# First feed-forward stage: eight inner tiles summed with k outermost, its modulation piece by piece, and the last norm by tokens

## The chip, the cores and the metric

One core of one Trainium2 chip runs the whole program in one launch. The metric is the device time of an execution in microseconds. The engines are TensorE (PE, with its weight load PEld), VectorE (DVE), ScalarE (ACT), GpSimd (POOL) and SyncE (SP); SP and ACT issue the DMAs here.

## The reference, cut to what matters

256 tokens of width 1024 pass through two stacked networks of two layers each, in float32. Each layer of the first has a half-step feed-forward block, a mixer and a second half-step feed-forward block. The change touches the very first block and the very last norm:

```python
mod = (cond @ ada_w[l] + ada_b[l]).reshape(B, 9, D)[:, None]        # cond = silu(c), one row
u = modulate(rmsnorm(h, norm_ffn1[l]), mod[:, :, 0], mod[:, :, 1])  # x * (1 + scale) + shift
h = h + 0.5 * (1.0 + mod[:, :, 2]) * swiglu(u, ffn1_wg[l], ffn1_wu[l], ffn1_wd[l])
...
return rms_norm(x, final_norm_g)
```

`swiglu(u, wg, wu, wd)` is `(silu(u @ wg) * (u @ wu)) @ wd`, with an inner width of 2816.

## The kernel before, in words

Activations lie transposed, 8 tiles `k` (or `d`) of 128 channels by 256 tokens. A feed-forward stage has 22 inner tiles `n` of 128 channels. A product is made of three fp32r matmuls (`mm3`, L685): every weight tile and every activation is split into a high part and a low rest (high x high, high x low, low x high).

**Weights.** All weights stand in one DRAM stream of fills of up to 1 MB (`Stream`, L104), in the order of use. SP loads fill after fill into a ring of three slots (L2192); fill n waits until fill n-3 has been split. A fill holds two grains of eight 128x128 tiles. For each grain ACT writes `high` (L1180) and DVE writes `low` (L1621) into a ring of four grain buffers, so grain n waits until TensorE has read grain n-4. In the first stage fill n holds the eight k tiles of gate tile n and the eight of up tile n.

**Modulation.** Scale, shift and gates are products of one row with 1024x1024 matrices. They are not done on TensorE: 240 pieces of 128x1024 come in by DMA, and DVE multiplies each with `cond` and sums along the row ("dot", L1603). After eight pieces of a job a column `mods` of 8 values per partition is made (L1609). The first 16 pieces are the scale (0 to 7) and the shift (8 to 15) of the first norm. Fourteen of them come as pairs, five pairs issued by ACT (L1556, L1562), two by SP (L2180) ahead of the weights; the last two are issued by SP behind fill 0, and fill 2 waits until they have landed. Later pieces are issued by ACT and summed by DVE at a set rate per grain (`RATE_IN` 0.36, `RATE_OUT` 0.48, `AdaTurn` L390).

**The first stage.** TensorE turns x (L1092), ACT copies it to `h`, ACT squares, TensorE sums the squares with a matrix of ones, ACT takes log and exp to get 1/rms (`rs`). DVE makes `gcol` = (scale + 1) * gain when all eight pieces of the scale are in, then tile by tile `tmp` = h * gcol * rs (L1642), ACT adds the shift and writes the high part of `u` (L1218), DVE its low part (L1675). Meanwhile TensorE runs 75 matmuls whose result nobody reads (`IDLE_FIRST`, L673). Then `ffn` (L790) goes tile by tile: for each n all eight k of gate, then of up, 48 matmuls.

**The end.** The last stage is a norm. DVE adds the residual into `h` (L1712), ACT squares (L1234), GpSimd sums the squares of d 0 to 6 (L2099), TensorE sums over channels, ACT makes `rs`, DVE scales eight tiles (L1642), TensorE turns them back (L1108), DVE and ACT copy the four halves out of PSUM, SP stores them (L2201).

## Time and profile before

| | us |
|---|---|
| median of three runs | 2042.57 |
| lowest and highest | 2035.29, 2044.64 |
| the profiled execution's own time | 2043.53 |
| its span | 2041.7 |
| TensorE busy in the span | 1964.3 (96%) |
| VectorE busy | 1472.4 (72%) |
| ScalarE busy | 1040.1 (51%) |
| GpSimd busy | 119.3 (6%) |
| moved by DMA | 466.41 MB, 228 GB/s on average |

The span runs from the first to the last instruction of the profile; the execution's own time is 1.8 us longer. The granted clock of TensorE is given as a share of 2.4 GHz: 1.00 is 2.4 GHz, 0.50 is 1.2 GHz.

### The profile page before, as it was taken

How to read it: one execution, taken by the hardware profiler on the slowest of the kernel's cores; microseconds unless marked ns; L12 is line 12 of the kernel's file. 1: busy time of each engine (PE TensorE's matmuls, PEld its weight loads, DVE VectorE, ACT ScalarE, POOL GpSimd, SP SyncE). 2: the span in 40 equal slices, each digit the busy share in tenths (PEclk: the TensorE clock that was granted, in tenths of full speed). 3: DMA queues.
4: the chain of work that ended last, by engine and by line, in shares of the span. 5: the costliest groups of instructions: out<-in, count | busy, mean ns of one | idle time of the engine just before them, and what ended most of it. 6: DMA issues, size and time to landing. Idle time of an engine off the chain costs nothing.

```text
span 2041.7 us, 38306 instructions
## 1 busy us (share of the span) xinstructions
PE 1964.3 (96%) x16103; PEld 1916.9 (94%) x16103; DVE 1472.4 (72%) x2251; ACT 1040.1 (51%) x1613; POOL 119.3 (6%) x113
## 2 busy tenths in 40 slices
PE   5999999999999999999999989998999899999998
PEld 5999989989999999999899989998999899999998
DVE  6777786877677777868777757778767777776554
ACT  4454556455545454563654455464554455545553
POOL 0000002200000000021000010001000100010000
PEclk9999999999999999999999999999999999999999
DMA  8778565557786776755577756466678665544552
GB/s 336 292 263 289 207 239 178 196 211 269 263 300 219 261 285 225 259 187 198 211 279 262 284 176 210 172 226 230 216 262 288 224 207 195 200 161 161 196 196 104
DMA packets 83852, 466.41 MB, mean 228 GB/s; under 512 B 9440, under 2 KB 9568, under 8 KB 44512
## 3 DMA queue, kind: packets, MB, share of 16 engines
q1 hardware_dynamic: 47472, 330.78, 45.3%
q10 hardware_dynamic: 36208, 133.18, 18.2%
q8 instruction: 126, 2.06, 0.4%
q14 instruction: 46, 0.38, 0.0%
HBM read 462.88 MB, written 1.05 MB: 227 GB/s over the span
## 4 chain that ended last, share of the span: by engine, by line
PE 83%; DVE 9%; ACT 4%; issue 1%; DMA 1%; POOL 1%; SPq 0%; ACTq 0%; DVEq 0%
PE bank L683 82%; DVE low L1621 3%; DVE ada_ring L1603 1%; DMA ring<-stream 1%; ACT high L1180 1%; DVE u_split L1675 1%; DVE tmp L1642 1%; PE bank L968 1%; ACT u_split L1218 0%; POOL region L2129 0%; ACT rs L1201 0%; DVE region L2010 0%; ACT rs L1204 0%; DVE xa L1745 0%; ACT L1284 0%
## 5 line engine op out<-in xcount | busy, mean ns | idle before, releaser
L683 PE MATMUL bank<-u_split,high 128*128 128x256 f32 x6464 | 1132.3, 280 | 19.5 <-DVE low L1621 10.1
L1621 DVE TENSOR_TENSOR low<-ring,high 128x1024 fp32r<-128x1024 f32 x616 | 753.6, 1233 | 371.8 <-issue 229.7
L683 PEld LDWEIGHTS bank<-u_split,high 128*128 128x128 f32 x6464 | 981.0, 188 | 29.9 <-DVE low L1621 10.9
L683 PE MATMUL bank<-u_split,low 128*128 128x256 f32 x3232 | 897.4, 278 | 0.0
L1180 ACT ACTIVATE high<-ring 128x1024 fp32r<-128x1024 f32 x616 | 618.7, 1046 | 99.9 <-PE bank L683 86.0
L683 PEld LDWEIGHTS bank<-u_split,low 128*128 128x128 f32 x3232 | 607.5, 188 | 0.4
L683 PE MATMUL bank<-hid,high 128*128 128x256 f32 x2112 | 363.8, 278 | 0.7 <-DVE low L1621 0.7
L683 PEld LDWEIGHTS bank<-hid,high 128*128 128x128 f32 x2112 | 319.2, 188 | 0.9 <-DVE low L1621 0.9
L1603 DVE SCALAR_TENSOR_TENSOR ada_ring<-ada_ring,cond 128x1024 f32<-128x1024 f32 x242 | 300.3, 1241 | 0.0
L683 PE MATMUL bank<-hid,low 128*128 128x256 f32 x1056 | 293.1, 278 | 0.0
L683 PEld LDWEIGHTS bank<-hid,low 128*128 128x128 f32 x1056 | 199.6, 189 | 0.0
L1246 ACT ACTIVATE sil<-bank 128x256 f32<-128x256 f32 x132 | 51.1, 387 | 249.9 <-PE bank L683 249.8
L1252 ACT ACTIVATE hid<-sil 128x256 fp32r<-128x256 f32 x132 | 55.5, 420 | 96.3 <-DVE sil L1724 96.3
L2099 POOL TENSOR_TENSOR tmp<-tmp 128x256 f32<-128x256 f32 x36 | 26.6, 740 | 1197.2 <-ACT tmp L1234 1197.2
L1234 ACT ACTIVATE tmp<-h 128x256 f32<-128x256 f32 x48 | 20.1, 419 | 139.6 <-DVE h L1712 139.6
L683 PE MATMUL bank<-region 128*128 128x256 f32 (+2 forms) x312 | 71.1, 354 | 4.9 <-DVE xa L1745 4.0
L683 PE MATMUL bank<-high,u_split 128*128 128x256 f32 (+1 forms) x384 | 69.2, 280 | 2.5 <-ACT region L1284 2.5
L683 PEld LDWEIGHTS bank<-region 128*128 128x128 f32 (+1 forms) x312 | 54.2, 191 | 13.8 <-DVE xa L1745 4.8
L1642 DVE SCALAR_TENSOR_TENSOR tmp<-h,gcol,rs 128x256 f32<-128x256 f32 x88 | 41.7, 490 | 31.5 <-ACT rs L1204 31.4
L683 PEld LDWEIGHTS bank<-high,u_split 128*128 128x128 f32 x384 | 59.2, 188 | 2.9 <-ACT region L1284 1.6
L683 PE MATMUL bank<-merged,high 128*128 128x256 f32 x256 | 49.6, 298 | 9.1 <-DVE merged L2065 8.1
L1724 DVE TENSOR_TENSOR sil<-sil,bank 128x256 f32<-128x256 f32 x132 | 54.7, 414 | 4.8 <-ACT sil L1246 4.8
(193 smaller groups left out, 1837.7 us busy)
## 6 DMA issues: line engine op xcount, KB each, us to landing
ring<-stream SPq DMA_DIRECT2D x302, 1024.0 KB, 5.6
ada_ring<-ada ACTq DMA_DIRECT2D x240, 512.0 KB, 4.4
region<-ada ACTq DMA_DIRECT2D x5, 1024.0 KB, 12.1
ring<-stream SPq DMA_DIRECT2D x4, 640.0 KB, 4.5
region<-ada SPq DMA_DIRECT2D x2, 1024.0 KB, 20.2
region<-na_bias ACTq DMA_DIRECT2D x2, 1024.0 KB, 5.9
ring<-stream SPq DMA_DIRECT2D x4, 512.0 KB, 4.4
cst<-const SPq DMA_DIRECT2D x1, 1600.0 KB, 11.7
```

The lines of the kernel that those rows point to most:

```text
L683: return pe.e.matmul(out, lhs, rhs, start=start, stop=stop, skip_group_check=True)
L968: t = pe.e.transpose(b[:, k * T + a * P:k * T + (a + 1) * P], m.S[p][:, a * T + k * P:a * T + (k + 1) * P], m.c2("ident"))
L1180: act.e.activation(hi, src, ACT.Copy).then_inc(*act.done(("high", n)))
L1234: act.e.activation(m.squares[:, square_slot(d), :], m.hv[:, d, :], ACT.Square) \
L1246: act.e.activation(g, m.banks[act.bank("hid", f, n)][:, 0:T], ACT.Silu).then_inc(*act.done(("silu", f, n)))
L1252: act.e.activation(m.hid[0][:, n, :], g, ACT.Copy).then_inc(*act.done(("hid_high", f, n)))
L1603: dve.e.scalar_tensor_tensor(out=w, in0=w, scalar=1.0, in1=m.cond[:, block * D:(block + 1) * D], op0=ALU.mult, op1=ALU.mult, accum_out=m.s ...
L1621: dve.e.tensor_tensor(lo, src, hi.bitcast(F32), ALU.subtract).then_inc(*dve.done(("low", n)))
L1642: dve.e.scalar_tensor_tensor(out=out, in0=m.hv[:, d, :], scalar=gain[:, d:d + 1], in1=m.rs[:, 0:T], op0=ALU.mult, op1=ALU.mult).then_inc(* ...
L1675: dve.e.scalar_tensor_tensor(out=m.ul[:, e, :], in0=m.normed[:, e % 4, :], scalar=m.mod(shift)[:, e:e + 1], in1=m.uh[:, e, :].bitcast(F32) ...
L1724: dve.e.tensor_tensor(g, g, m.banks[dve.bank("hid", f, n)][:, T:2 * T], ALU.mult) \
L2099: pool.e.tensor_tensor(total, total, m.squares[:, square_slot(d), :], ALU.add) \
```

## The change

1. The first eight fills now hold, for one k each, the k-th tiles of gate and up of inner tiles 0 to 7 (16 tiles, two grains). TensorE runs those eight tiles with k outermost, each in a PSUM bank of its own (`ffn_first`), and starts step k as soon as `u` tile k is there. Tiles 8 to 21 stay as they were.
2. The pieces come as pairs of scale piece k and shift piece k. Pair 0 is issued by ACT, pairs 1 to 7 by SP, one behind each of fills 0 to 6. DVE makes one column of `gcol` for each k; GpSimd adds the bias of the shift and multiplies by `rs`; ACT scales by `gcol` and adds the shift.
3. The squares of x are summed by tokens, one half on ACT and one on DVE, and spread over the channels by a product of ones with a diagonal matrix. The 75 unread matmuls are gone.
4. ACT and DVE split the grains of tiles 8, 9 and 10 (16 to 20) between the eight activations of the first tiles, by a short table. No piece is loaded until tile 8; the rate in the first down phase is 0.74.
5. In the last norm ACT scales `h` by the gain as soon as a tile is there, TensorE turns tiles 0 to 5 inside the last down phase and 6 and 7 after it. The sum of squares gives one value per token, and `rs` is multiplied in as the halves leave PSUM.

```diff
+TOGETHER = 8
...
-        for n in range(FT):
+        if f == 0:
+            for k in range(KT):
+                row = self.fill_of(*[(what, layer, k, 1, col + P * n, P) for n in range(TOGETHER)
+                                     for what, col in ((gate, 0), (up, up_col))])
+                for half in range(2):
+                    self.part(row, ("first", k, half), half * GRAIN, TILES, P)
+        for n in range(TOGETHER if f == 0 else 0, FT):
...
+RATE_OUT_FIRST = 0.74
...
+    if key[:2] == ("down", 0):
+        return RATE_OUT_FIRST
...
+    return 18 if t < 3 else 19 if t < 5 else 20 if t < 7 else 21
...
+def first_two(m, dram, j):
+    return m.first_two(j), dram["ada1"][0:2, j * P:(j + 1) * P, :].rearrange("i p n -> p i n")
...
+    def start():
+        pe.wait_ge(("ones",), ("x",), ("ident",))
+        for d in range(0, KT, 2):
+            b = banks.open(4 + d // 2, "x", d // 2)
+            for i in range(2):
+                for a in range(TT):
+                    t = pe.e.transpose(b[:, i * T + a * P:i * T + (a + 1) * P], m.x[:, a, (d + i) * P:(d + i + 1) * P],
+                                       m.c1("ident"))
+            t.then_inc(*pe.done(("x_full", d // 2)))
+        b = banks.open(0, "norm", STAGES[0])
+        for a in range(TT):
+            pe.wait_ge(("diag", a))
+            t = mm(b[:, a * P:(a + 1) * P], m.ones[:, :], m.diag[:, a, :], True, True)
+        t.then_inc(*pe.done(("square_read", STAGES[0], KT - 1)))
...
+    def ffn_first(s):
+        for k in range(KT):
+            pe.wait_ge(("u", s, k))
+            u = m.uh[:, k, :], m.ul[:, k, :]
+            for half in range(2):
+                r, g = grain("first", k, half)
+                for j in range(4):
+                    n = 4 * half + j
+                    b = banks.open(n, "hid", 0, n) if k == 0 else m.banks[n]
+                    for i in range(2):
+                        t = mm3(b[:, i * T:(i + 1) * T], [x[:, 2 * j + i, :] for x in g], u, k == 0 and i == 0, k == KT - 1)
+                    points = ([("read", r)] if j == 3 else []) + ([("full", "hid", 0, n)] if k == KT - 1 else [])
+                    if points:
+                        t.then_inc(*pe.done(*points))
...
+            if s == STAGES[-2] and k == FT // 2 and d >= 2:
+                turn(d - 2)
...
+    def turn(d):
+        g, j = divmod(d, 4)
+        pe.wait_ge(("gained_out", d), ("c2",))
+        for a in range(TT):
+            b = banks.open(TT * g + a, "y", a, g) if j == 0 else m.banks[TT * g + a]
+            t = pe.e.transpose(b[:, j * P:(j + 1) * P], m.x_f[:, d, a * P:(a + 1) * P], m.c2("ident"))
+            if j == 3:
+                t.then_inc(*pe.done(("y_full", a, g)))
+    def finish(s):
+        turn(KT - 2)
+        b = banks.open(4, "norm", s)
+        pe.wait_ge(("square_sum", s, KT - 2))
+        for a in range(TT):
+            mm(b[:, 2 * a:2 * a + 2], m.squares[:, 0, a * P:(a + 1) * P], m.ones[:, 0:2], a == 0, False)
+        pe.wait_ge(("square", s, KT - 1))
+        for a in range(TT):
+            t = mm(b[:, 2 * a:2 * a + 2], m.squares[:, square_slot(KT - 1), a * P:(a + 1) * P], m.ones[:, 0:2], False, True)
+        t.then_inc(*pe.done(("square_read", s, KT - 1)))
+        turn(KT - 1)
...
+    def start(s):
+        def take(d):
+            act.wait_ge(("x_full", d // 2))
+            act.e.activation(m.h[:, d * T:(d + 2) * T], m.banks[act.bank("x", d // 2)], ACT.Copy) \
+                .then_inc(*act.done(("out", "x", d // 2), ("x_in", d // 2)))
+        act.e.dma_start(*first_two(m, dram, 0)) \
+            .then_inc(*act.done(("ada_in", 0), ("ada_in", KT), sem="first0", n=16))
+        act.e.preload_act_table_set(SILU)
+        act.wait_ge(("c", 0), ("eps",), ("ones",))
+        act.e.activation(m.cond[:, 0:D], m.cond[:, 0:D], ACT.Silu).then_inc(*act.done(("cond", 0)))
+        act.e.preload_act_table_set(LOG_EXP)
+        act.wait_ge(("x",))
+        act.e.activation(m.tmp[:, 512:512 + D], m.x[:, 0, :], ACT.Square, accum_out=m.tokens[:, 0:1]) \
+            .then_inc(*act.done(("token_square", 0)))
+        for d in (0, 2):
+            take(d)
+        split(1)
+        act.wait_ge(("square_read", s, KT - 1))
+        act.e.activation(m.rs[:, 0:T], m.banks[act.bank("norm", s)][:, 0:T], ACT.Ln, scale=1.0 / D, bias=m.eps[:, 0:1]) \
+            .then_inc(*act.done(("out", "norm", s), ("mean_log", s)))
+        act.wait_ge(("mean_log", s))
+        act.e.activation(m.rs[:, 0:T], m.rs[:, 0:T], ACT.Exp, scale=-0.5).then_inc(*act.done(("rs", s)))
+        for j in range(KT):
+            split(2 * j + 2)
+            act.wait_ge(("gcol_first", j), ("x_in", j // 2))
+            act.e.activation(m.fulls[:, j, :], m.hv[:, j, :], ACT.Identity, scale=m.gcol[:, j:j + 1]) \
+                .then_inc(*act.done(("gained", j)))
+            act.wait_ge(("normed_first", j))
+            act.e.activation(m.uh[:, j, :], m.fulls[:, j, :], ACT.Identity, bias=m.mod(("a", 0))[:, j:j + 1]) \
+                .then_inc(*act.done(("u_high", s, j)))
+            if j == 0:
+                for d in (4, 6):
+                    take(d)
...
+            if follows == STAGES[-1]:
+                act.wait_ge(("params",), ("hid_low", f, FT - 1))
+                act.e.activation(m.x_f[:, d, :], m.hv[:, d, :], ACT.Identity, scale=m.pc("out")[:, d:d + 1]) \
+                    .then_inc(*act.done(("gained_out", d)))
...
+    last = STAGES[-1]
+    act.wait_ge(("square_read", last, KT - 1))
+    sums = m.banks[act.bank("norm", last)][:, 0:2 * TT].rearrange("p (a n) -> p a n", n=2)[:, :, 0]
+    act.e.activation(m.token_rs[:, :], sums, ACT.Ln, scale=1.0 / D, bias=m.eps[:, 0:1]).then_inc(*act.done(("mean_log", last)))
+    act.wait_ge(("mean_log", last))
+    act.e.activation(m.token_rs[:, :], m.token_rs[:, :], ACT.Exp, scale=-0.5).then_inc(*act.done(("rs", last)))
+    act.wait_ge(("rs", last))
     for a in range(TT):
-        act.wait_ge(("y_full", a, 1))
-        act.e.activation(m.x[:, a, 512:1024], m.banks[act.bank("y", a, 1)], ACT.Copy) \
-            .then_inc(*act.done(("out", "y", a, 1), ("y_out", a, 1)))
+        act.wait_ge(("y_full", a, 0))
+        act.e.activation(m.y[:, a, 0:512], m.banks[act.bank("y", a, 0)], ACT.Identity, scale=m.token_rs[:, a:a + 1]) \
+            .then_inc(*act.done(("y_out", a, 0)))
...
+    def low_of(s, d, shift):
+        src = m.fulls[:, d, :] if s == STAGES[0] else m.normed[:, d % 4, :]
+        dve.wait_ge(("u_high", s, d))
+        dve.e.scalar_tensor_tensor(out=m.ul[:, d, :], in0=src, scalar=m.mod(shift)[:, d:d + 1],
+                                   in1=m.uh[:, d, :].bitcast(F32), op0=ALU.add, op1=ALU.subtract) \
+            .then_inc(*dve.done(("u", s, d)))
+    def start(s):
+        for j in range(KT):
+            dot(j)
+            dve.wait_ge(("ada", j), ("bias1",))
+            dve.e.scalar_tensor_tensor(out=m.gcol[:, j:j + 1], in0=m.sums[:, j:j + 1], scalar=m.bias1[:, j:j + 1],
+                                       in1=m.pa(s[1], "nf1")[:, j:j + 1], op0=ALU.add, op1=ALU.mult) \
+                .then_inc(*dve.done(("gcol_first", j)))
+            dot(KT + j)
+            if j == 0:
+                dve.wait_ge(("x",))
+                dve.e.scalar_tensor_tensor(out=m.tmp[:, 512 + D:512 + 2 * D], in0=m.x[:, 1, :], scalar=1.0, in1=m.x[:, 1, :],
+                                           op0=ALU.mult, op1=ALU.mult, accum_out=m.tokens[:, 1:2]) \
+                    .then_inc(*dve.done(("token_square", 1)))
+                dve.wait_ge(("ident",), ("token_square", 0), ("token_square", 1))
+                for a in range(TT):
+                    dve.e.tensor_scalar(m.diag[:, a, :], m.c1("ident"), m.tokens[:, a:a + 1], None, ALU.mult) \
+                        .then_inc(*dve.done(("diag", a)))
+            split(2 * j + 2)
+            low_of(s, j, ("a", 0))
...
+            together = f == 0 and t <= TOGETHER
+            if together:
+                split(first + wanted_first(t))
+            elif t < FT:
                 split(first + 2 * t + 3)
...
+    dve.wait_ge(("rs", STAGES[-1]))
     for a in range(TT):
-        dve.wait_ge(("y_full", a, 0))
-        copy(m.x[:, a, 0:512], m.banks[dve.bank("y", a, 0)], ("out", "y", a, 0), ("y_out", a, 0))
+        dve.wait_ge(("y_full", a, 1))
+        dve.e.tensor_scalar(m.y[:, a, 512:1024], m.banks[dve.bank("y", a, 1)], m.token_rs[:, a:a + 1], None, ALU.mult) \
+            .then_inc(*dve.done(("y_out", a, 1)))
 
 
...
+    def start(s):
+        pool.wait_ge(("params",))
+        pool.e.tensor_scalar(m.bias1[:, :], m.pc("bias", 0, KT), 1.0, None, ALU.add).then_inc(*pool.done(("bias1",)))
+        for j in range(KT):
+            n = KT + j
+            pool.wait_ge(("ada", n))
+            pool.e.tensor_tensor(m.mods[:, n:n + 1], m.sums[:, n:n + 1], m.pc("bias", n, 1), ALU.add) \
+                .then_inc(*pool.done(("shift_first", j)))
+            pool.wait_ge(("gained", j), ("rs", s))
+            pool.e.tensor_tensor(m.fulls[:, j, :], m.fulls[:, j, :], m.rs[:, 0:T], ALU.mult) \
+                .then_inc(*pool.done(("normed_first", j)))
...
+    sp.e.dma_start(m.par[:, :], dram["params"]).then_inc(*sp.done(("params",), sem="params", n=16))
     sp.e.dma_start(m.x, dram["x"].rearrange("(a p) n -> p a n", p=P)).then_inc(*sp.done(("x",), sem="x", n=16))
-    sp.e.dma_start(m.par[:, :], dram["params"]).then_inc(*sp.done(("params",), sem="params", n=16))
-    for i in (3, 5):
-        sp.e.dma_start(*first_pair(m, dram, i)) \
-            .then_inc(*sp.done(("ada_in", 2 * i), ("ada_in", 2 * i + 1), sem=f"first{i}", n=16))
     for n, f in enumerate(STREAM.fills):
-        if n == 1:
-            for i in range(FIRST - 2, FIRST):
-                sp.e.dma_start(m.ada_piece(i), first_piece(dram, i)) \
-                    .then_inc(*sp.done(("ada_in", i), sem=f"first{i - FIRST // 2 + 1}", n=16))
-        if n == 2:
-            sp.wait_ge(("ada_in", FIRST - 1))
+        if n == TOGETHER + 2:
             sp.e.dma_start(m.cond[:, D:2 * D], dram["cond"][:, D:2 * D]).then_inc(*sp.done(("c", 1), sem="cb", n=16))
         if n >= SLOTS:
             sp.wait_ge(*STREAM.read_out[n - SLOTS])
         sp.e.dma_start(m.slot_whole(n), f.source(dram)).then_inc(*sp.done(("fill", n), sem=f"fill{n % SLOTS}", n=16))
-        if n == 8:
+        if n < KT - 1:
+            sp.e.dma_start(*first_two(m, dram, n + 1)) \
+                .then_inc(*sp.done(("ada_in", n + 1), ("ada_in", KT + n + 1), sem=f"first{n + 1}", n=16))
+        if n == TOGETHER + 4:
```

How the change moves instructions, without times. VectorE at the start of the program, before (`region<-region,cond` and `ada_ring<-ada_ring,cond` are dots, `low` is a grain's rest):

```order
L1603 SCALAR_TENSOR_TENSOR region,sums<-region,cond 128x1024 x8
L1609 TENSOR_TENSOR mods<-sums,par 128x8
L1603 SCALAR_TENSOR_TENSOR region,sums<-region,cond 128x1024 x6
L1621 TENSOR_TENSOR low<-ring,high 128x1024 x2
L1659 SCALAR_TENSOR_TENSOR gcol<-mods,par 128x8
L1642 SCALAR_TENSOR_TENSOR tmp<-h,gcol,rs 128x256 x2
L1603 SCALAR_TENSOR_TENSOR ada_ring,sums<-ada_ring,cond 128x1024 x2
```

And in the changed program, as far as the first tile of `u`:

```order
L1703 SCALAR_TENSOR_TENSOR region,sums<-region,cond 128x1024
L1763 SCALAR_TENSOR_TENSOR gcol<-sums,bias_72,par 128x1
L1703 SCALAR_TENSOR_TENSOR region,sums<-region,cond 128x1024
L1769 SCALAR_TENSOR_TENSOR tmp,tokens<-region 128x1024
L1774 TENSOR_SCALAR tmp<-cst,tokens 128x128 x2
L1728 TENSOR_TENSOR low<-ring,high 128x1024 x2
L1755 SCALAR_TENSOR_TENSOR u_split<-full,mods,u_split 128x256
```

Two dots instead of sixteen stand ahead of the first `u` tile; each further k repeats dot, `gcol`, dot, two `low`, `u_split`.

SyncE's DMAs at the start, before:

```order
L2175 DMA cond<-cond 128x1024
L2176 DMA cst<-const 128x128
L2177 DMA region<-x 128x2x1024
L2178 DMA par<-params 128x514
L2180 DMA region<-ada 128x2x1024 x2
L2192 DMA ring<-stream 128x2048
```

And in the changed program:

```order
L2316 DMA cond<-cond 128x1024
L2317 DMA cst<-const 128x128
L2318 DMA par<-params 128x514
L2319 DMA region<-x 128x2x1024
L2325 DMA ring<-stream 128x2048
L2327 DMA region<-ada 128x2x1024
```

Fill 0 moves ahead of all pairs but the one of ACT, and then fills and pairs alternate. TensorE at the very end of the changed program (the rows ahead are the last products of the down phase):

```order
L704 MATMUL bank<-hid,low 128x256
L883 MATMUL bank<-cst,region 128x128 x2
L704 MATMUL bank<-ones,tmp 128x2 x4
L883 MATMUL bank<-cst,region 128x128 x2
```

Four of the sixteen turns are left behind the last product; the other twelve stand inside the down phase in pairs.

## Rows read from the trace of the kernel before

**Rows 1.** Timeline of TensorE, first 42 us: start us, length us, instruction, idle before.
```profile
13.74 3.65 PE L1092 MATMUL bank<-cst,region 128*128 128x128 f32 x16 [13.74 <-DMA region<-x]
19.80 6.30 PE L683 MATMUL bank<-tmp,ones 128*128 128x256 f32 x16 [2.42 <-ACT tmp L1197]
30.59 11.31 PE L683 MATMUL bank<-high 128*128 128x256 f32 x75 [4.48 <-ACT high L1180]
41.74 0.40 PE L683 MATMUL bank<-u_split,high 128*128 128x256 f32 x2
```
**Rows 2.** Chain that ended last, first 50 us: start us, length us, what.
```profile
4.03 25.43 DMA ring<-stream
```
**Rows 3.** Windows of TensorE: stretch, length, busy (matmuls), granted clock, DMA share, GB/s.
```profile
28.00:29.00 1.00, 0.00 (x0) 0.74 0.95 389
30.50:35.00 4.50, 4.41 (x20) 0.50 0.96 365
35.00:36.00 1.00, 1.00 (x10) 0.85 0.93 324
41.70:85.30 43.60, 43.60 (x387) 1.00 0.75 279
```
**Rows 4.** Timeline of the last 12 us, all engines.
```profile
2030.50 0.48 DVE L1712 SCALAR_TENSOR_TENSOR h<-bank,mods,h 128x256 f32<-128x256 f32 x1 [7.00 <-PE bank L683]
2031.02 0.42 ACT L1234 ACTIVATE tmp<-h 128x256 f32<-128x256 f32 x1 [7.07 <-DVE h L1712]
2031.48 0.70 PE L683 MATMUL bank<-tmp,ones 128*128 128x256 f32 x2 [0.59 <-ACT tmp L1234]
2032.22 0.47 ACT L1201 ACTIVATE rs<-bank,eps 128x256 f32<-128x256 f32 x1 [0.79 <-PE bank L683]
...
2033.18 3.25 DVE L1642 SCALAR_TENSOR_TENSOR h<-h,par,rs 128x256 f32<-128x256 f32 x8 [2.20 <-ACT rs L1204]
2033.72 4.95 PE L1108 MATMUL bank<-cst,h 128*128 128x128 f32 x16 [1.53 <-DVE h L1642]
...
2037.12 2.58 SPq L2201 DMA_DIRECT2D out<-region  x4
...
2038.71 0.60 ACT L1584 ACTIVATE region<-bank 128x512 f32<-128x512 f32 x1 [1.11 <-PE bank L1108]
```
**Rows 5.** Windows from the start: stretch, busy of PE, PEld, DVE, ACT, POOL, clock, DMA share, GB/s.
```profile
0.00:11.50 11.50, 0.00 (x0) 0.00 (x0) 2.38 (x4) 2.34 (x2) 1.33 (x7) 1.00 0.81 299
0.00:14.10 14.10, 0.36 (x2) 0.39 (x3) 3.13 (x5) 2.34 (x2) 1.33 (x7) 1.00 0.85 318
0.00:29.46 29.46, 9.95 (x32) 8.05 (x32) 14.97 (x26) 9.02 (x15) 1.33 (x7) 0.98 0.94 367
```
**Rows 6.** DMA view of 1985.5 to 1988 us, where SyncE's queue alone moves data.
```profile
DMA packets 117, 0.96 MB, mean 383 GB/s; under 512 B 0, under 2 KB 0, under 8 KB 0
```
**Rows 7.** Timeline of VectorE, first 40 us.
```profile
8.48 1.22 DVE L1603 SCALAR_TENSOR_TENSOR region<-region,cond 128x1024 f32<-128x1024 f32 x1 [8.48 <-DMA region<-ada]
...
9.63 1.22 DVE L1603 SCALAR_TENSOR_TENSOR region<-region,cond 128x1024 f32<-128x1024 f32 x1
...
23.39 0.17 DVE L1609 TENSOR_TENSOR mods<-sums,par 128x8 f32<-128x8 f32 x1
...
31.14 2.35 DVE L1621 TENSOR_TENSOR low<-ring,high 128x1024 fp32r<-128x1024 f32 x2
...
37.64 0.48 DVE L1675 SCALAR_TENSOR_TENSOR u_split<-tmp,mods,u_split 128x256 fp32r<-128x256 f32 x1 [0.58 <-ACT u_split L1218]
```
**Rows 8.** Timeline of ScalarE, first 32 us.
```profile
6.09 1.06 ACT L1560 ACTIVATE cond<-cond 128x1024 f32<-128x1024 f32 x1 [3.05 <-DMA cond<-cond]
...
29.48 2.01 ACT L1180 ACTIVATE high<-ring 128x1024 fp32r<-128x1024 f32 x2 [5.44 <-DMA ring<-stream]
```
**Rows 9.** GpSimd's operations on 128x256: group, count, busy us, mean ns, idle before.
```profile
L2099 POOL TENSOR_TENSOR tmp<-tmp 128x256 f32<-128x256 f32 x36 | 26.6, 740 | 1197.2 <-ACT tmp L1234 1197.2
```
**Rows 10.** Waits of TensorE over the whole span: us in total, times, longest.
```profile
PE bank L683 <- DVE low L1621: 17.4, 18, 2.9
```

150 lines of the change are left out of this document (63 added, 87 removed).

## The prediction

> **What bounds the kernel now.** The page says that TensorE is busy 96% of the span, so time can only be won where it has no real products. I read its timeline first, at both ends. At the start [rows 1] it turns x from 13.74 us, sums squares until 19.80 + 6.30 = 26.10, runs 75 unread matmuls from 30.59, and begins the first real product at 41.74. The chain [rows 2] shows why: the first fill of weights, queued behind the pieces, lands 4.03 + 25.43 = 29.46 us after the start, and the dots, `gcol` and `u` come behind. Then the windows [rows 3]: from 41.7 to 85.3 TensorE has no gap. These are the 8 x 48 = 384 matmuls of tiles 0 to 7, so one takes 43.6 / 384 = 0.1135 us and a tile 5.45. A k step of the change is also 48 matmuls (8 tiles, gate and up, 3 each). The end is the timeline's last 12 us [rows 4]: from the last residual add at 2030.50 to the span's end at 2041.7 it takes 11.2 us, one engine after another.
>
> The windows also give the clock [rows 3]. It is 0.74 on average between 28 and 29 us, so it fell from 2.4 to 1.2 GHz at about 28.5, 2.4 us after TensorE had stopped. The 0.85 between 35 and 36 puts its return at 35.3, 4.7 us after work began at 30.59. At the low level 20 matmuls took 4.41 us, 0.22 each.
>
> **The start, first step.** Named transfers are the program's shapes. Before, 10.29 MB stood up to and with fill 0 on both queues, and 367 GB/s x 29.46 us = 10.81 MB had moved when it landed [rows 5]: 0.52 MB more, in flight. In the changed program x has 2.95 MB up to and with it (`cond` 0.52, `ident` 0.07, parameters 0.26, pair 0 on ACT's queue 1.05, x 1.05), fill 0 has 4.00. With 0.52 added that is 3.47 and 4.52 MB, which had moved by 11.5 us (299 x 11.5 = 3.44) and 14.1 us (318 x 14.1 = 4.48) [rows 5]. From there SP's queue alone feeds the chip, 2.1 MB a step; where it was alone it moved 383 GB/s, the edges of a fill included [rows 6], so a step's data take 5.5 us at most.
>
> The path to the first `u` tile, from these:
> - VectorE: dot 0 at 8.48, as before, 1.15 from one dot to the next [rows 7]; both and `gcol` are done by 11. Square of half of x 11.5 to 12.7, two diagonals by 13.4 (not seen; between 0.17 for 128x8 and 0.48 for 128x256 each [rows 7]).
> - TensorE: 16 turns, 3.65 us [rows 1], 11.5 to 15.2. Two products with the diagonals, by 15.75 (0.23, a turn, to 0.35, half of the 0.70 [rows 4]).
> - ScalarE: `cond` is ready at 7.15 [rows 8]. Square 11.5 to 12.6, two copies at 0.60 [rows 4], `high` of grain 0 14.1 to 15.1 (1.0 each [rows 8]). Log and exp at most 0.47 each [rows 4], 16.8. `high` of grain 1 17.85, gain 0.42, GpSimd's product 0.74 [rows 9], shift 0.42, VectorE's rest 0.48 [rows 7], with hand-offs: `u` tile 0 is whole at 20.1.
>
> So real products begin at 20.1 instead of 41.74. The least known here is the landing of x; no better than before (13.7) would cost 2.2.
>
> **The eight steps.** TensorE stands from 15.75 to 20.1, longer than the 2.4 us after which the clock fell, so I let step 0 run low for 4.7 us: 21 matmuls at 0.22, 27 at 0.1135, 7.8 us, end at 27.9. Of the later steps VectorE is the nearest rival engine: two dots 2.44, `gcol` 0.17, two `low` 2.35, rest 0.48 [rows 7], together 5.44 against TensorE's 5.45. It starts at 20.1, so `u` tile 7 is there at 20.1 + 7 x 5.44 = 58.2, ahead of step 7's begin at 27.9 + 6 x 5.45 = 60.6. ScalarE's relay for a step (`high`, gain, GpSimd, shift, rest: 1.05 + 0.42 + 0.74 + 0.42 + 0.48 and hand-offs, some 3.5 us behind the read that frees the grain) fits into 5.45. Fill 7 lands at 14.1 + 7 x 5.5 = 52.6, in time. TensorE ends tile 7 at 27.9 + 7 x 5.45 = 66.0, before at 85.3: **19.3 us earlier**.
>
> Hand-over, counted from the end of tile 7: grain 17 is freed by step 6 at -5.45, its `high` done at -4.4; a table load of 1.28 (ScalarE's 2.34 busy us before 11.5 [rows 5] less the 1.06 of `cond` [rows 8]) puts the first silu at -3.1. A tile passes silu, product and `high` in 3 x 0.42 = 1.25 (one activation of 128x256 [rows 4], the product taken as one), a tile with a grain ahead of it in 3.0 (`high` 1.0 and `low` 1.17 more, less an overlap of 0.4). The table puts grains 18 to 20 ahead of tiles 2, 4 and 6, so tile 7 is through at -3.1 + 5 x 1.25 + 3 x 3.0 = 12.2, grain 21's `high` behind the silu of tile 8 at 13.6, its `low` at 14.8. TensorE wants it for the second half of tile 10, at 2.5 x 5.45 = 13.6. It comes about 1 us late; the bounds are 0 and one `high` plus one `low`, 2.2. I take 1.0, which leaves **18.3**.
>
> **The tail.** Gone from the path are eight scalings, 3.25 us [rows 4], and most of the 16 turns. New from the add at 2030.50: add and square 0.98 [rows 4], four matmuls of two columns 0.5 (not seen: 0.06 to the old 0.74 between square and log), log and exp on two columns 0.55 (0.2 to 0.94, the full width), two 128x512 evictions on each engine 1.35 [rows 4]. From the last eviction (38.71 + 0.60 = 2039.31) to the end it took 2.4 before; the four issues now stand closer, I add 0.4. Sum 6.2 against 11.2: 5.0 won. Against it stand twelve turns inside the last down phase, where TensorE has no gap: 12 x 0.228 [rows 1] = 2.7 (3.7 at the tail's 4.95 / 16). ScalarE's eight extra activations hide in its idle time (7.07 us ahead of the last square). Net **2.3** (1 to 3).
>
> **Costed at nothing.** The 16 dots of the first down phase (10 before): 22 `low`, 16 dots, 8 adds at 1.22, 1.22 and 0.48 are 50 us in 60 us of products. By the program's rates the pieces then stand at 41 of the 40 that the next norm needs (42 before), so no norm has to wait. But all later dots stand about a piece later, and many change place with a `low`. TensorE waited for `low` 18 times, 17.4 us in all [rows 10], and one exchange moves a `low` by 1.22 either way; I take 0, with 3 on each side.
>
> **Sum.** 2043.5 (own time) - 18.3 - 2.3 = 2022.9. The median shown lies 1 us below that execution: **2022**.
>
> **A rule against this change.** The rows give one slow step of eight. The Trainium skill, "TensorE: Matmul & The Clock Gate", section on HAM oscillation, warns of just this loop: where each k tile waits for its transfer the clock is throttled again every time, and it advises to run all of k for a tile before waiting. By it the other seven steps would also lose 2.3 each, 16 us, on top of the waits. It hangs on the waits being long; that is the slower case below.
>
> **Rivals.**
> - *No slow step*: transposes and diagonals keep the clock up. Step 0 takes 5.45, VectorE's 58.2 then decides, tile 7 ends at 63.7: 2020.6. For it: the mean clock of 0.98 over the first 29.46 us [rows 5] has room for the fall at 28.5 alone, none in the 2.42 us ahead of 19.80 [rows 1]. Against it: the stop here is 4.3 us long.
> - *The relay binds*: with every hand-off VectorE needs 7.0 us a step. `u` tile 7 comes at 20.1 + 7 x 7.0 = 69.1, tile 7 ends at 74.6, 8.6 later: 2031. For it: VectorE's 5.44 has no slack; against it: its own operations overlap by 0.07 each.
> - *Slower*: SP's queue alone cannot feed both streams, so TensorE waits in every step and its clock falls each time. At half the rate a step's data take 10.2 us, `u` tile 7 comes at 20.1 + 71.4, the step takes 7.8, end 99.3, 14 us after the old 85.3: 2043.5 + 14 + 1.0 - 2.3 = 2056. It decides from 8.5 us a step, some 245 GB/s. Against it: 383 GB/s [rows 6].
> - *The mixers take it back*: the exchanged dots cost 8 us: 2031.
> - *It does not start early*: a transfer or wait not seen here holds `u` tile 0 until near 40 us: 2039.
>
> **Numbers.** Forecast 0.62 (its own range 2017 to 2027), no slow step 0.10, relay 0.13, mixers 0.08, no early start 0.03, slower 0.04. Half a per cent, 10 us, is about what a measurement of this kernel can tell. Faster by more: forecast, no slow step, relay and three quarters of the mixers' case, 0.91; within: 0.05; slower: 0.04. Range 2014 to 2032: below, no slow step, no late grain, the mixers' 3 and the scatter of runs; above, relay and mixers.
>
> **What would show it.** First real product near 20 us, `u` tiles not later than TensorE asks, granted clock 0.50 for some 5 us in step 0 only, tile 8 beginning near 66, at the end some 6 us behind the last add. Wrong if gaps stand between the k steps, if the clock falls more than once, or if the time between tile 8 and the last down phase is not that of before.

## The result, and the profile after

The changed kernel takes 2033.0 us (median of 20 runs; the kernel before has 2044.87 in 20 runs beside it, 2.3 us above the 2042.57 from which the prediction counted). The ratio of the means is 0.9953 with an interval of 0.9935 to 0.9971: 9.6 us less (5.9 to 13.3), just within the half per cent that the prediction took for what a measurement can tell; the median is 1 us above the upper end of its range. One run of the changed kernel, of 2059.09 us, is left out of the ratio as a slow one. The profiled execution took 2031.49 us, span 2029.5 (before 2043.53 and 2041.7). So something like half of the 20.6 us of the sum (18.3 + 2.3) came out. Where is the rest?

First the start, in the windows of the changed kernel (columns as in [rows 5]):

```profile
16.00:18.00 2.00, 0.00 (x0) 0.00 (x0) 1.17 (x2) 1.60 (x3) 0.33 (x1) 0.94 0.98 408
18.00:20.00 2.00, 0.00 (x0) 0.00 (x0) 0.84 (x2) 0.93 (x3) 1.03 (x1) 0.50 1.02 412
22.00:24.00 2.00, 2.00 (x12) 2.00 (x11) 2.00 (x4) 0.83 (x2) 1.28 (x2) 0.50 0.96 393
24.00:26.00 2.00, 2.00 (x17) 2.00 (x17) 0.91 (x1) 0.46 (x2) 1.50 (x1) 0.85 1.07 430
26.00:28.00 2.00, 2.00 (x20) 2.00 (x19) 1.88 (x5) 1.01 (x3) 0.00 (x0) 1.00 1.02 422
34.00:66.00 32.00, 28.48 (x239) 27.49 (x238) 25.46 (x41) 14.30 (x21) 13.93 (x10) 1.00 0.73 275
```

TensorE stands from 15.3 to 20.15 us, its clock falls before 18 and is back near 24.6, once, as the prediction had it. But from 34 to 66 us it is busy only 28.48 of 32 us, and the granted clock is 1.00 all the while, so it waits. The view of its waits says for whom, here from 20 to 84 us (six times; 4.9 us of it is the first u; the other five are gaps between k steps, the prediction's own sign of being wrong):

```profile
PE bank L704 <- DVE u_split L1755: 8.4, 6, 4.9
```

Now one k step, three timelines of the changed kernel from 45 to 52 us, VectorE, ScalarE and GpSimd:

```profile
45.49 0.48 DVE L1755 SCALAR_TENSOR_TENSOR u_split<-full,mods,u_split 128x256 fp32r<-128x256 f32 x1 [1.17 <-ACT u_split L1321]
45.89 1.22 DVE L1703 SCALAR_TENSOR_TENSOR region<-region,cond 128x1024 f32<-128x1024 f32 x1
47.29 1.22 DVE L1703 SCALAR_TENSOR_TENSOR region<-region,cond 128x1024 f32<-128x1024 f32 x1
48.44 2.36 DVE L1728 TENSOR_TENSOR low<-ring,high 128x1024 fp32r<-128x1024 f32 x2
51.96 0.49 DVE L1755 SCALAR_TENSOR_TENSOR u_split<-full,mods,u_split 128x256 fp32r<-128x256 f32 x1 [1.17 <-ACT u_split L1321]
...
47.41 0.51 ACT L1318 ACTIVATE full<-h,gcol 128x256 f32<-128x256 f32 x1
51.42 0.51 ACT L1321 ACTIVATE u_split<-full,mods 128x256 fp32r<-128x256 f32 x1 [3.50 <-POOL full L2228]
...
48.60 1.11 POOL L2225 TENSOR_TENSOR mods<-sums,par 128x1 f32<-128x1 f32 x1 [3.69 <-DVE region L1703]
49.66 1.73 POOL L2228 TENSOR_TENSOR full<-full,rs 128x256 f32<-128x256 f32 x1
```

Read it as a circle. u is whole at 45.97, VectorE does its dots until 48.52, GpSimd adds one column (1.11 us), multiplies (1.73, against the 0.74 of [rows 9]), ScalarE shifts until 51.93, VectorE's rest follows at 51.96: 6.47 us a step instead of 5.45. ScalarE stands 3.50 us for GpSimd, VectorE 1.17 for ScalarE. GpSimd's add ends at 49.71, about when the first of the two `low` (48.44 + 1.18) does, and its product 0.59 us behind the second (50.80): it looks as though it moved only where no `low` ran. Tile 7 ends at 71.2 us, not at the 66.0 of the forecast (85.3 before).

The end, in the changed kernel's timeline, which answers to [rows 4]:

```profile
2022.14 0.48 DVE L1832 SCALAR_TENSOR_TENSOR h<-bank,mods,h 128x256 f32<-128x256 f32 x1 [7.25 <-PE bank L704]
2022.66 0.42 ACT L1336 ACTIVATE tmp<-h 128x256 f32<-128x256 f32 x1 [6.92 <-DVE h L1832]
2023.13 0.61 PE L704 MATMUL bank<-ones,tmp 128*128 128x2 f32 x4 [0.46 <-ACT tmp L1336]
2023.78 0.26 ACT L1682 ACTIVATE token_rs<-bank,eps 128x2 f32<-128x2 f32 x1 [0.30 <-PE bank L704]
2024.07 0.20 ACT L1684 ACTIVATE token_rs<-token_rs 128x2 f32<-128x2 f32 x1
2024.31 1.41 DVE L2210 TENSOR_SCALAR region<-bank,token_rs 128x512 f32<-128x512 f32 x2 [1.68 <-ACT token_rs L1684]
2025.07 1.81 SPq L2337 DMA_DIRECT2D out<-region  x4
```

From the last add to the end it takes 2029.5 - 2022.14 = 7.4 us, against 11.2 before and 6.2 in the prediction. To the end of the evictions it takes 3.6 (3.4 were costed); the last one ends at 2025.72, and from there to the end it takes 3.8 (2.4 + 0.4 were given).

**Two paces.** One more thing has to be known before times are compared. Two windows of 20 us, without a wait of TensorE and at the full clock, of the changed kernel, and then of a second profile of the same kernel (run e4, below):

```profile
620.00:640.00 20.00, 20.00 (x178) 20.00 (x178) 12.91 (x19) 10.39 (x15) 0.00 (x0) 1.00 0.75 274
1060.00:1080.00 20.00, 20.00 (x172) 20.00 (x171) 13.82 (x21) 8.92 (x15) 0.00 (x0) 1.00 0.73 258
```

```profile
620.00:640.00 20.00, 20.00 (x172) 20.00 (x172) 14.26 (x20) 9.53 (x15) 0.00 (x0) 1.00 0.68 256
1060.00:1080.00 20.00, 20.00 (x179) 20.00 (x178) 14.03 (x20) 10.40 (x15) 0.00 (x0) 1.00 0.73 261
```

TensorE gets through 178 or through 172 matmuls. By the start times of the records one follows the other after 113.3 or after 117.8 ns, and a pace holds until the stream is disturbed, at times by no more than 20 ns (kernel before, at 1134.7 us). At the slower one a whole FFN stage (1584 matmuls) takes 7 us more. So below a span is also given **free of the paces**: the intervals between 111.5 and 119.5 ns (or the same multiple of it, where records are missing) are added up, and what they are above 113.33 ns each is taken off.

| kernel | span | slow pace | free of it |
|---|---|---|---|
| before / again (e9) | 2041.7 / 2050.5 | 16.7 / 27.7 | 2025.0 / 2022.8 |
| changed / again (e4) / again (e16) | 2029.5 / 2031.4 / 2038.1 | 18.5 / 20.6 / 26.3 | 2011.0 / 2010.8 / 2011.8 |
| e1 lows last | 2037.8 | 16.9 | 2020.9 |
| e2 add on VectorE | 2031.2 | 22.9 | 2008.3 |
| e3 dots ahead | 2025.2 | 14.7 | 2010.5 |
| e5 clock kept | 2051.4 | 40.1 | 2011.3 |
| e6 rs first | 2037.6 | 33.8 | 2003.8 |
| e7 / e14 rs first, early pieces | 2032.7 / 2023.2 | 31.3 / 17.6 | 2001.4 / 2005.6 |
| e10 old tail | 2029.1 | 18.7 | 2010.4 |
| e11 rate | 2027.0 | 16.4 | 2010.6 |
| e13 early pieces alone | 2025.5 | 18.9 | 2006.6 |
| e8 / e12 / e15, clock kept too | 2035.7 / 2022.8 / 2039.6 | 28.4 / 15.2 / 30.3 | 2007.3 / 2007.6 / 2009.3 |

Profiles of one kernel then differ by 2.2, 1.0 and 4.2 us (before, changed, e7 and e14) where the spans differ by 8.8, 8.6 and 9.5: good for differences of 5 us, not of 2. By the means of these rows the change is worth 2023.9 - 2011.2 = 12.7 us, inside the timed 5.9 to 13.3.

One thing the table does not take off. Behind tile 7 and before the end the granted clock falls to 0.50 another four to eight times in each of these profiles, as in the changed kernel from 885 to 888 us, where TensorE gets through 16 matmuls in 3 us. What the products in these later stretches take above 113.33 ns adds up to 11.3 and 11.2 us in the two profiles of before, to 7.7, 11.1 and 6.0 in the three of the changed kernel, to 9.0 in e14 and 4.8 in e7. Between e7 and e14 that is as much as their 4.2; between the profiles of the changed kernel, which agree without it, it is not, so it can't simply be taken off. By the means of these sums up to 3 us of the 12.7 may be this.

### The profile page after: what moved, and what is told of

The parts are those of the page before. It is cut to its first block, busy times and chain, and to the rows that moved or that the text cites. A ratio compares the mean times of both kernels' runs of the same rounds, so it can differ in the third digit from the quotient of the medians.

```text
span 2029.5 us, 38168 instructions
## 1 busy us (share of the span) xinstructions
PE 1947.2 (96%) x16020; PEld 1901.1 (94%) x16020; DVE 1469.0 (72%) x2244; ACT 1041.2 (51%) x1623; POOL 140.3 (7%) x130
## 4 chain that ended last, share of the span: by engine, by line
PE 72%; DVE 12%; ACT 4%; issue 2%; POOL 1%; DVEq 0%; ACTq 0%
PE bank L704 71%; DVE low L1728 4%; DVE ada_ring L1703 2%; ACT high L1246 1%; DVE tmp L1749 1%; DVE u_split L1755 1%; PE bank L1047 1%; DVE region L1887 0%; ACT u_split L1284 0%; DVE region L2133 0%; POOL region L2269 0%; DVE region L2184 0%; ACT rs L1267 0%; ACT rs L1270 0%; DVE region L1697 0%
## 5 line engine op out<-in xcount | busy, mean ns | idle before, releaser
L704 PE MATMUL bank<-u_split,high 128*128 128x256 f32 x6464 | 1137.5, 281 | 26.3 <-DVE u_split L1755 17.4
L704 PEld LDWEIGHTS bank<-u_split,high 128*128 128x128 f32 x6464 | 982.8, 188 | 37.9 <-DVE u_split L1755 18.9
L1336 ACT ACTIVATE tmp<-h 128x256 f32<-128x256 f32 x48 | 20.1, 418 | 145.7 <-DVE h L1832 145.7
L704 PE MATMUL bank<-high,u_split 128*128 128x256 f32 (+1 forms) x384 | 68.4, 279 | 2.1 <-DVE low L1728 2.1
L1853 DVE TENSOR_TENSOR hid<-sil,hid 128x256 fp32r<-128x256 f32 x132 | 55.5, 420 | 6.8 <-ACT hid L1361 6.8
L704 PE MATMUL bank<-merged,high 128*128 128x256 f32 x256 | 48.0, 292 | 11.8 <-DVE merged L2188 8.3
## 6 DMA issues: line engine op xcount, KB each, us to landing
region<-ada SPq DMA_DIRECT2D x6, 1024.0 KB, 12.7
```

Of the source, the lines that this page charges most:

```text
L704: return pe.e.matmul(out, lhs, rhs, start=start, stop=stop, skip_group_check=True)
L1336: act.e.activation(m.squares[:, square_slot(d), :], m.hv[:, d, :], ACT.Square) \
L1853: dve.e.tensor_tensor(m.hid[1][:, n, :], g, m.hid[0][:, n, :].bitcast(F32), ALU.subtract) \
```

## The experiments

Theory A: GpSimd's two operations stand in the chain of every step, and GpSimd and VectorE keep each other from working. Rivals: B, they are that long by themselves there; C, VectorE's own load is the bound; M, the moved dots cost the mixers; H, the order of the grains and pieces costs the hand-over. P stands for the two paces as the cause of the scatter.

**e1: VectorE's `low` behind its rest of u**, so that it stands still while GpSimd works.

```diff
-            split(2 * j + 2)
             low_of(s, j, ("a", 0))
+            split(2 * j + 2)
```

> VectorE takes its two `low` of a step behind its rest of u instead of ahead of it, so it stands still while GpSimd adds and multiplies; nothing else differs. Theory A (GpSimd's two operations are in the chain of every k step, and each is held while VectorE runs a `low`): the 128x1 add falls from 1.11 to some 0.2 us, the product from 1.72 to some 0.75, and a step becomes dots 2.62 + add 0.2 + product 0.75 + shift 0.5 + rest 0.48 + hand-offs 0.4 + two `low` 2.35 = 7.3 us, so tile 7 ends near 20 + 7 x 7.3 + 5.45 = 76.5 (70.9 in the changed kernel). Theory B (the two operations are that long by themselves there): 1.1 and 1.7 stay, a step takes 9.1 us, tile 7 ends near 89. If the steps did not hang on this relay at all, the period would stay at 6.47.

GpSimd's groups between 26 and 76 us, and the same view of the changed kernel (26 to 70 us):

```profile
L2228 POOL TENSOR_TENSOR full<-full,rs 128x256 f32<-128x256 f32 x6 | 4.4, 733 | 0.0
L2225 POOL TENSOR_TENSOR mods<-sums,par 128x1 f32<-128x1 f32 x6 | 1.1, 190 | 35.7 <-DVE region L1703 29.8 <-DVE ada_ring L1703 6.0
```

```profile
L2228 POOL TENSOR_TENSOR full<-full,rs 128x256 f32<-128x256 f32 x6 | 10.3, 1724 | 0.0
L2225 POOL TENSOR_TENSOR mods<-sums,par 128x1 f32<-128x1 f32 x6 | 6.6, 1106 | 22.1 <-DVE region L1703 18.4 <-DVE ada_ring L1703 3.7
```

The same twelve operations take 733 and 190 ns instead of 1724 and 1106. B falls. The step grows to 6.83 us (7.3 expected), tile 7 ends at 74.2 (76.5 expected).

**e2: the shift's add on VectorE.**

```diff
             dot(KT + j)
+            dve.wait_ge(("ada", KT + j))
+            dve.e.tensor_tensor(m.mods[:, n:n + 1], m.sums[:, n:n + 1], ...) \
...
-            pool.e.tensor_tensor(m.mods[:, n:n + 1], m.sums[:, n:n + 1], ...) \
```

> The 128x1 add of the shift's bias moves from GpSimd to VectorE, behind its second dot (one more operation of some 0.17 us there). Theory A (GpSimd held by `low`): the product is asked for at the end of the dots, waits for the first `low` to end and runs between the two, so it shows some 1.7 us from its start or starts late, but ends 0.9 earlier in the step than now; the period falls from 6.47 to between 5.6 and 5.9 us, tile 7 ends near 20 + 7 x 5.75 + 5.45 = 66. Theory B (long by itself): the product takes 1.7 wherever VectorE stands, period 5.6 to 5.7. Theory C (the period is VectorE's own busy time with its gaps, not the relay): the period grows by 0.17, to 6.6.

VectorE and GpSimd in one step:

```profile
41.92 0.71 DVE L1769 TENSOR_TENSOR mods<-sums,par 128x1 f32<-128x1 f32 x1
42.55 2.35 DVE L1728 TENSOR_TENSOR low<-ring,high 128x1024 fp32r<-128x1024 f32 x2
...
41.87 0.75 POOL L2228 TENSOR_TENSOR full<-full,rs 128x256 f32<-128x256 f32 x1 [4.00 <-ACT full L1318]
```

Here GpSimd came first, by 0.05 us, and is not held; now VectorE's add of one column takes 0.71 us, until GpSimd's product ends (0.16 in the first four steps, where it ran alone). Most steps take 5.8 to 6.0 us, one 6.7, tile 7 ends at 68.4 (66 expected): between A and C, since VectorE pays what GpSimd is spared.

**e3: the dots of the next k ahead of the rest of u.**

```diff
-            split(2 * j + 2)
-            low_of(s, j, ("a", 0))
+            split(2 * j + 2)
+            column(j + 1)
+            low_of(s, j, ("a", 0))
```

(`column(j)` is the two dots and `gcol` of j; k = 0 and k = 1 stand apart.)

> VectorE takes the two dots and `gcol` of the next k ahead of its rest of u of this k, so the relay over ScalarE and GpSimd has a whole step to come back; GpSimd's add and product stay. If the relay's length alone makes the period (A and B), VectorE has no more idle time and the period falls to its busy time, 5.45 us, tile 7 ends near 20.5 + 7 x 5.45 + 5.45 = 64 to 66. If GpSimd's operations, when they run, hold VectorE in turn (A in its strict form: only one of the two works at a time), the period is 5.45 + 0.2 + 0.75 = 6.2 to 6.4 us, tile 7 ends near 69 to 71, and VectorE's operations look longer by what GpSimd took.

```profile
40.28 2.35 DVE L1728 TENSOR_TENSOR low<-ring,high 128x1024 fp32r<-128x1024 f32 x2
42.55 1.76 DVE L1703 SCALAR_TENSOR_TENSOR region<-region,cond 128x1024 f32<-128x1024 f32 x1
...
41.84 1.38 POOL L2237 TENSOR_TENSOR full<-full,rs 128x256 f32<-128x256 f32 x1 [1.44 <-ACT full L1318]
```

GpSimd's product waits for the second `low` and then runs; VectorE's dot, ready at 42.55, takes 1.76 us instead of 1.22, the 0.54 that the product still needs. VectorE has no idle time left, a step takes 5.75 to 5.86 us: with the relay hidden, the bound is VectorE's 5.45 plus what GpSimd takes from it. Both halves of A are seen here, each engine held by the other. The 6.2 of its strict form did not come: the one-column add takes 0.37 us in these steps, most of it beside VectorE's rest of u. Tile 7 ends at 68.8, yet nothing of the win reaches the end: behind it VectorE stands 7.71 us for a piece that ScalarE issued at 85.69, and the `low` behind that dot is late:

```profile
94.83 1.23 DVE L1703 SCALAR_TENSOR_TENSOR ada_ring<-ada_ring,cond 128x1024 f32<-128x1024 f32 x1 [7.71 <-DMA ada_ring<-ada]
```

**e4, e9, e16: the changed kernel and the kernel before once more** (no edit).

> The changed kernel, once more, with a profile. Theory P (TensorE's stream runs at one of two paces, 113 or 118 ns a matmul, whatever the kernel, and keeps it until a wait breaks the stream): k period 6.47 +- 0.05, tile 7 ending at 70.9 +- 0.3 and tail 7.4 +- 0.2 as before, but the stretches at the slow pace lie in other stages than 990 to 1180 us, and the span differs by some microseconds for that reason alone. Rival (the slow pace from 990 us on is the change's, by where the dots now stand): the same stage is slow again.

> The kernel before, once more, with a profile. Theory P (the scatter of the times is the two paces of TensorE, 113.3 and 117.8 ns from one matmul to the next): with what the slow matmuls took over 113.3 ns taken off, the span of before is 2041.7 - 16.7 = 2025.0 us, and this run gives the same within 0.5, whatever its own time is; the changed kernel gives 2029.5 - 18.5 = 2011.0 and 2031.4 - 20.6 = 2010.9 in its two profiles, so the change is worth 14.0 us free of the paces. Rival (the scatter has other causes): the two differ by some microseconds.

> The changed kernel timed beside them on the same chip: 0.994 to 0.996 of the kernel before, as at first.

e4 has the same period (6.47), tile 7 at 71.3 (70.9 expected), and its slow stretches elsewhere, as the windows above show: P holds for the changed kernel within 1 us. For the kernel before it missed its half microsecond: 2.2 between the two profiles, so waits scatter too. e16, timed: 0.9948 (0.9925 to 0.9971).

**e5: the clock kept.** The changed kernel with 28 unread matmuls behind the products with the diagonals.

> TensorE runs 28 unread matmuls between the products with the diagonals and the first real product, so its clock should not fall (granted 1.00 from 16 to 30 us instead of 0.50 between 18 and 24). Theory A (the relay over ScalarE and GpSimd sets the steps): step 0 ends near 25.6 instead of 27.8, but u tile 1 still comes near 26.1 and the period stays 6.47, so tile 7 still ends at 70.9 +- 0.5: the slow step of the forecast, 2.3 us there, is worth nothing here. If TensorE's own pace set the start, tile 7 would end 2.3 us earlier, at 68.6.

```profile
18.00:20.00 2.00, 0.94 (x8) 0.73 (x7) 0.84 (x2) 0.62 (x2) 1.34 (x1) 1.00 1.01 408
22.00:24.00 2.00, 2.00 (x20) 2.00 (x20) 2.00 (x3) 1.14 (x2) 0.97 (x1) 1.00 0.95 389
```

The clock stays at 1.00, and tile 7 ends at 71.3 all the same: as expected, the slow step costs nothing while u is what TensorE waits for.

**e6, e7, e14: GpSimd out of the steps.** It multiplies x by rs without waiting for the steps' dots and `gcol`; ScalarE adds the column and applies scale and bias at once, to u high and to the full u. e7 and e14 also issue pieces 16 to 18 right behind the last dot of the start and use the table `18 + t // 2`.

```diff
-            pool.wait_ge(("gained", j), ("rs", s))
-            pool.e.tensor_tensor(m.fulls[:, j, :], m.fulls[:, j, :], m.rs[:, 0:T], ALU.mult) \
+            pool.wait_ge(("x_in", j // 2), ("rs", s))
+            pool.e.tensor_tensor(m.fulls[:, j, :], m.hv[:, j, :], m.rs[:, 0:T], ALU.mult) \
...
+            act.e.activation(m.uh[:, j, :], m.fulls[:, j, :], ACT.Identity, scale=m.gcol[:, j:j + 1],
+                             bias=m.mod(("a", 0))[:, j:j + 1]).then_inc(*act.done(("u_high", s, j)))
```

> GpSimd multiplies x by rs ahead of the loop (it needs neither dot nor `gcol`), its add moves to ScalarE, which makes u high and the full u with scale and bias in two activations, and VectorE subtracts them: no operation of GpSimd is left in the chain of a step. Theory A: a step's relay is 0.2 + 0.5 + 0.5 behind the second dot, hidden under the two `low` (2.35), VectorE has no idle time, the period falls from 6.47 to 5.45 to 5.6 us and tile 7 ends near 19.6 + 7.8 + 7 x 5.45 = 65.6, the 66.0 of the forecast. If transfers or ScalarE were the next bound, the period would stay over 5.8. Hand-over: the pieces 16 to 18 are still issued behind the silu of tile 8, among three fills; as in the run with the dots ahead I expect 3 to 5 us of wait there, in which most of the 5.3 us won at tile 7 are lost again, so the time stays within 3 us of the changed kernel's.

> As the run before, but ScalarE issues pieces 16 to 18 as soon as the last dot of the start has read their slots, ahead of tile 0's silu, and the table puts one grain ahead of every second tile (18 + t // 2). Theory (the win at tile 7 is lost because VectorE waits for pieces issued too late, and `low` stands behind those dots): the waits of TensorE between tile 7 and 110 us fall from several us to under 1.0 in all, and the whole win of 5.3 us is still there at 130 us (grain 32's `low` 5 to 7 us earlier than in the changed kernel). Rival (TensorE waits for the fills themselves): the waits stay.

> The version without GpSimd in the steps and with the early pieces, now timed. Its profile put tile 7 at 65.5 and, free of the paces, its span 9.6 us under the changed kernel's and some 22.5 under the mean of the two profiles of before. If the accounting of the paces holds, the ratio to the kernel before is 0.987 to 0.991 and it lies 7 to 10 us under the changed kernel timed beside it; if TensorE's slow pace takes the gain back, it is within 4 us of it.

VectorE in a step of e14, and TensorE's waits there from 20 to 110 us:

```profile
45.73 2.35 DVE L1738 TENSOR_TENSOR low<-ring,high 128x1024 fp32r<-128x1024 f32 x2
48.00 0.42 DVE L1765 TENSOR_TENSOR u_split<-full,u_split 128x256 fp32r<-128x256 f32 x1
```

```profile
PE bank L704 <- DVE u_split L1765: 4.5, 1, 4.5
PE bank L704 <- DVE low L1738: 1.5, 1, 1.5
```

The rest of u follows the `low` with no idle time, u comes every 5.15 us, TensorE waits for it only once, before the first product, and tile 7 ends at 66.5, 65.6 and 66.2 us in the three profiles: the 66.0 of the forecast, with the same slow step. The transfers keep up, so their rival falls. The hand-over's 1.5 to 1.7 us stay, late pieces or not: e6 had expected 3 to 5, in which its gain would be lost again, and e7 under 1.0; both missed. Timed, e14 is at 0.9926 (0.9899 to 0.9953), 4.5 us under e16 beside it, where 0.987 to 0.991 and 7 to 10 us had been expected. The intervals of the two overlap: that e14 beats the kernel before is shown by the timing; that it beats the changed kernel rests on the traces, on the 5 us at tile 7 and on the accounting, whose scatter is nearly as large.

**e8, e12, e15: with the clock kept as well.** e8 takes u of k = 0 ahead of the second grain, e12 the rest of u between the two `low`, e15 changes nothing else.

> All of it: rs ahead of the loop, pieces 16 to 18 early, the new table, 28 unread matmuls that keep the clock, and u of k = 0 ahead of the second grain's `high` and `low`. Theory A: first real product near 18.7, step 0 at full clock, tile 7 ends near 18.7 + 8 x 5.45 = 62.3 (70.9 in the changed kernel), hand-over loses under 1 us, so 8 to 9.5 us less than the changed kernel: 2024 +- 4 (the scatter of the two paces), about 0.990 of the kernel before. If the low clock or the relay were not what held the start, the gain over the changed kernel stays below 5 us.

> rs ahead of the loop, pieces 16 to 18 early, the new table, the 28 unread matmuls, and VectorE's rest of u between its two `low`. Theory A: first real product at 19.8 as in the run with the early pieces, step 0 at full clock, u tile 1 at 25.2 instead of 26.4, so tile 7 ends 2 us earlier, near 63.5 (65.5 there; 71.1 in the changed kernel). Free of the paces that is some 11 us under the changed kernel, 2000 us of span, 25 under the kernel before: a ratio of 0.987 to 0.990 with the paces as they fall.

> As e14, with the 28 unread matmuls that keep the clock. u tile 1 came at 26.4 there and step 0 ended at 27.6 at the low clock; at the full clock it would end at 25.3, so that TensorE waits for u tile 1 instead: tile 7 at 64.7, some 0.9 earlier, no difference that can be timed.

All three miss: tile 7 at 68.0, 68.0 and 69.2 (62.3, 63.5 and 64.7 expected), times 0.9916 (0.9882 to 0.9950), 0.9937 (0.9911 to 0.9964) and 0.9928 (0.9902 to 0.9954). In e8 and e15 step 0 ended at 25.1 and 26.1 us, and TensorE then stood 3.13 and 1.95 us for u of k = 1, because GpSimd's products of the other k stood against VectorE's work there, as this `low` of e8 shows (1.75 instead of 1.22) and the four products beside it (1.6 us each):

```profile
24.37 1.75 DVE L1744 TENSOR_TENSOR low<-ring,high 128x1024 fp32r<-128x1024 f32 x1
...
20.30 6.40 POOL L2246 TENSOR_TENSOR full<-h,rs 128x256 f32<-128x256 f32 x4 [0.45 <-ACT h L1299]
```

And the clock that was kept fell now, in step 1. Windows of e15:

```profile
26.00:28.00 2.00, 0.08 (x1) 0.00 (x0) 2.00 (x3) 1.30 (x2) 1.70 (x2) 1.00 1.02 412
28.00:30.00 2.00, 1.97 (x13) 1.97 (x14) 1.96 (x4) 0.00 (x0) 0.00 (x0) 0.78 0.99 399
30.00:32.00 2.00, 2.00 (x12) 2.00 (x10) 2.00 (x4) 1.32 (x3) 0.00 (x0) 0.50 1.05 432
```

So the slow step was moved, not saved. In e12, where TensorE stood 1.50 us at that place, the clock stayed; but there the relay (1.8 us) no longer fits behind one `low`, and a step takes 5.80.

**e10: the old tail; e11: the old places of the dots; e13: the early pieces alone** (of each a part of its cut, in this order; e13 also issues the pieces early as e7 does).

```diff
-            if s == STAGES[-2] and k == FT // 2 and d >= 2:
-                turn(d - 2)
...
-RATE_OUT_FIRST = 0.74
+RATE_OUT_FIRST = 0.7745
...
-    return 18 if t < 3 else 19 if t < 5 else 20 if t < 7 else 21
+    return 18 + t // 2
```

> The changed kernel with the end of the kernel before: last norm by rows, scalings and 16 turns behind it, no turns in the last down phase. By the forecast's term the tail is worth 2.3 us (path 5.0 shorter, 2.7 for the turns): free of the paces the span is 2011.0 + 2.3 = 2013.3. From the rows of the changed kernel's trace (path 3.8 shorter, twelve turns at 0.19) it would be 1.5: 2012.5. If the turns cost nothing in the last down phase, 3.8: 2014.8. All up to the last down phase as in the changed kernel.

> The changed kernel with a rate of 0.7745 instead of 0.74 for dots in the first down phase: 42 pieces are then done at its end, as in the kernel before, with the same remainder, so all dots of the mixers stand where they stood there. Theory M (the change's shifted dots cost the stages behind the first FFN 1 to 3 us, which the forecast set to 0): free of the paces, the offset to the kernel before, -13.4 or -12.3 at the end of the hand-over and -10.4 at the last down phase, stays at -12.3 to -13.4 up to there, so the span is 2 to 3 us shorter than the changed kernel's: 2008 to 2009. Rival (the loss is of the paces' or of another origin): 2011.0 +- 0.5.

> The changed kernel with nothing but the early issue of pieces 16 to 18 and the table 18 + t // 2; the relay stays. Theory A: tile 7 still ends near 71.2 (period 6.47). Theory H (the hand-over's loss of 1 to 2 us is grain 21's `low`, behind the products of the eight tiles, and the dots' pieces): the waits between tile 7 and 115 us, 0.74 + 0.41 and 1.47 + 0.43 in two profiles of the changed kernel, fall under 0.5 in all. Rival: ScalarE's and VectorE's work on the eight tiles is the limit whatever its order, and a wait of 1 to 2 us only moves.

I compare the starts of the n-th `low` with those of the kernel before, free of the paces. From n = 592, ahead of the turns, to the end the three profiles of the changed kernel gain 2.5, 2.5 and 2.5 us, and e11, with the same tail, 2.5; e10 gains 0.0. So the new tail is worth 2.5. But as a whole e10 came out 0.6 us below the changed kernel, not 1.5 or more above it, since between n = 32 and n = 592 it gained 2.2 where the changed kernel lost 1.9, with the same program up to there: a total can't show 2 us here. In e11 the offset stays where the hand-over left it (-11.8 at n = 32, -12.4 at 128, -11.9 at 592), while in the changed kernel it runs from -13.4 over -16.5 to -11.5: the moved dots win 3 us and lose them again, and somewhat more. But its other two profiles lose 0.9 and 1.4, e10 gains, and e11's span free of the paces, 2010.6, is what M's rival had given (2011.0, against 2008 to 2009): M is not shown as a cost, and is too small to be excluded here. In e13 TensorE's wait for `low` only moved (1.7 us, 0.5 and 1.4 in two profiles of the changed kernel), so neither this order of the grains nor the late pieces are shown as its cause; that its span came out 4 us shorter I can't explain.

## Why the prediction was wrong

- **Start, first step: right in sum, in part by luck.** First real product at 20.15 us (20.1), one slow step that ends at 27.8 (27.9). x landed as costed, at 11.5. But the gain of tile 0 was done at 17.59 us instead of 18.27, and GpSimd's product behind it took 1.36 instead of 0.74: two errors of some 0.6 us cancel, and the second was a first sign of what held the steps.
- **The eight steps: here it failed.** The step was: "ScalarE's relay for a step ... some 3.5 us ... fits into 5.45". That set it against the wrong thing, namely against TensorE's step, beginning with the read that frees the grain. The circle begins with the second dot, and runs through VectorE itself: 2.6 us of dots, then add, product, shift and rest. In this circle stood an add that the sum had left out, at 1.11 us, and the product at 1.72 instead of 0.74. So u comes every 6.47 us. The prediction had this as a rival (7.0 us a step, 2031 us) and gave it 0.13: too little, as its own sum left VectorE 0.01 us of slack in a step. That the rival's 2031 lies near the measured 2033 is luck: it has tile 7 end at 74.6, 3.4 later than it did, and has no loss beyond the forecast's in the stages behind. Cost: 71.2 - 66.0 = 5.2 us (5.5 by the mean of five profiles). e1 shows why the two are long, e6, e7 and e14 that tile 7 ends near 66 without them.
- **Product at 0.74.** The duration came from another place in the program [rows 9], where VectorE does no work beside any of the 36. The trace of before had the answer elsewhere. A product of GpSimd of another shape takes 1.31 us with no VectorE work beside it, and 2.14 where it meets a `low`; VectorE's dot behind that `low` takes 2.31 instead of 1.22:

```profile
367.07 1.31 POOL L2124 TENSOR_TENSOR rope_t<-region,cst 128x512 f32<-128x512 f32 x1
369.25 2.14 POOL L2124 TENSOR_TENSOR rope_t<-region,cst 128x512 f32<-128x512 f32 x1 [0.87 <-DVE region L1862]
...
369.02 1.22 DVE L1621 TENSOR_TENSOR low<-ring,high 128x1024 fp32r<-128x1024 f32 x1
370.16 2.31 DVE L1603 SCALAR_TENSOR_TENSOR ada_ring<-ada_ring,cond 128x1024 f32<-128x1024 f32 x1
```

The Trainium skill, "SBUF — State Buffer", section on who interferes with whom, says that a VectorE instruction with two inputs in SBUF contends with a GpSimd instruction that reads SBUF, and that the ports they share are an exclusive lock. The rows agree in both directions: 1.72 against 0.73 us for GpSimd (e1), 0.71 against 0.16 for one column and 1.76 against 1.22 for a dot on VectorE (e2, e3).
- **The rule that was weighed**, on the clock falling at every k step: in the changed kernel TensorE waits 3.5 us in five steps, 0.7 each, and the granted clock stays at 1.00 from 34 to 66 us; a stop of 1.50 us (e12) left it there too. Where u of k = 1 came 1.95 and 3.13 us late (e15, e8), the clock that had been kept fell to 0.50, once. The rule is that of the Trainium skill, "TensorE: Matmul & The Clock Gate", section on HAM oscillation, of a clock throttled again at each k tile that waits for its transfer. The trace shows no such fall at each step here.
- **Hand-over: too small.** Five profiles have this start (the changed kernel's three, e10 and e11), tile 7 ends in them at 71.5 us in the mean, in the two of the kernel before at 84.9: 13.4 ahead. Behind the hand-over (n = 32) they are 12.0 ahead, free of the paces: 1.4 us lost instead of 1.0, on bounds of 0 to 2.2.
- **Tail: right in sum, 2.5 for 2.3, by two errors**: the path is 7.4 instead of 6.2, 3.8 won instead of 5.0, which leaves about 1.3 for the turns instead of 2.7.
- **Costed at nothing:** the mixers lost 1.8 us in the mean of the changed kernel's three profiles (from 12.0 ahead behind the hand-over to 10.2 at n = 592), inside the 3 that were allowed. e10 gained 2.2 over the same stretch of the same program, and e11 ties the loss to no cause.

Together 12.0 - 1.8 + 2.5 = 12.7 us, the accounting free of the paces, 7.9 short of the 20.6, of which 5.9 are lost by the end of tile 7. That the timing shows 9.6 lies within its interval; which of two kernels draws more of the slow pace, no run here settles. The forecast's 2022 was counted from a median 2.3 us below that of the 20 runs, so that much of its distance from 2033 is no error of the steps.

## What to carry to other kernels

Where a loop passes a value over several engines, add up the whole circle back to the engine that starts it, with every small operation on it, and hold it against the period, not against another engine's step. Take a duration on GpSimd only from a place where VectorE does there what it will do here, and look at the longest of a group beside its mean; move work that needs nothing from the loop ahead of it. Before two profiles are compared in total, compare stretches without waits: equal work in unequal time there belongs to neither edit.

## What was not expected of the hardware

- TensorE's stream of 128x256 fp32r matmuls steps at 113.3 or at 117.8 ns, with the granted clock at 1.00 in both (179 or 172 in 20 us). In the 18 profiles of the table the slower pace cost 14.7 to 40.1 us. What decides it stays open.
- GpSimd and VectorE held each other: 128x1 add 190 ns with VectorE idle, 1106 beside its `low`; on VectorE 0.71 us beside a product of GpSimd, 0.16 alone.
- A dot of VectorE that met GpSimd's product took 1.76 us instead of 1.22.
